# Two-part matmuls in half of the second layer, and tap products shared between three engines

## The edit

A set `CUT` of half units of the second layer is now split as in the first layer: 65 of 128 on a latent core and 40 on the context core. The normalised input `h1` and the conv result `y2T` are split too, by ScalarE and VectorE, in groups of four tiles. Of each four conv tiles, the second gets its tap products from ScalarE (31 scaled copies) and the fourth from GpSimd (one multiplication), both in one buffer `products_s`; VectorE still makes all sums. Several tiles move in memory, `gate1` is made five units later, and the ring's feeds of ScalarE and VectorE are spread over the conv tiles.

```diff
+H_GROUPS = (2, 3, 0, 1)
+SCALAR_TILE, POOL_TILE = 1, 3
-LATE += [(52, "gate1", 0), (53, "gate1", 1), (54, "gate1", 2), (55, "gate1", 3)]
+LATE += [(57, "gate1", 0), (58, "gate1", 1), (59, "gate1", 2), (60, "gate1", 3)]
+def split_halves(kd):
+    both = list(range(U_GLU)) + list(range(U_GLU + 2, U_GLU + 8)) + list(range(U_P + 4, W_UNITS))
+    both += list(range(U_P - (2 if kd.ctx else 6), U_P))
+    one = [] if kd.ctx else list(range(U_GLU + 8, U_P - 6, 2))
+    return sorted([2 * u + part for u in both for part in range(2)] + [2 * u for u in one])
+CUT = {kd: split_halves(kd) for kd in (C_KIND, L_KIND)}
...
-        def direct(n):
-            return n >= 2 * U_GLU
+        def direct(kd, n):
+            return n not in CUT[kd]
...
# sync_program: final_g is loaded later
-            feed(U_GLU + 4)
-            sp.wait_ge(w_used, half_used(2 * U_GLU - 1))
+            feed(U_P + 7)
+            sp.wait_ge(w_used, half_used(2 * U_P - 1))
...
# tensor_program, unit
-                        elif c == C_GLU:
+                        elif C_GLU <= c < C_GLU + 2 and direct(kd, n):
                             pe.wait_ge(h1_full, kt // 4 + 1)
+                        elif C_GLU <= c < C_GLU + 2:
+                            pe.wait_ge(h1_ready, H_GROUPS.index(kt // 4) + 1)
+                        elif c >= C_P and direct(kd, n):
+                            pe.wait_ge(y2_ready, kt // 4 + 1)
                         elif c >= C_P:
-                            pe.wait_ge(y2_ready, kt // 4 + 1)
+                            pe.wait_ge(y2l_ready, kt // 4)
...
# scalar_program
+            for i, g in enumerate(H_GROUPS):
+                feed(U_GLU + 3 + i)
+                act.wait_ge(h1_full, g + 1)
+                act.activation(h_hi[:, 4 * g:4 * g + 4], h1[:, 4 * g:4 * g + 4], ACT.Copy).then_inc(h1h_ready, 1)
+            feed(U_GLU + 12)
+            def tap_products(f):
+                if f // 4:
+                    act.wait_ge(products_used, f // 4 * 2)
+                rows = products_s[:, 0:kd.out * TAPS].rearrange("p (b a) -> p b a", a=TAPS)
+                for a in range(TAPS):
+                    c, t = PC_TAPS + f * TAPS + a, kd.before - TAPS // 2 + a
+                    last = act.activation(rows[:, :, a], uT[:, f, t:t + kd.out], ACT.Copy, scale=par[:, c:c + 1])
+                last.then_inc(products_ready, 1)
             for j in range(4):
+                u = U_GLU + 8 * (j + 1)
                 tanh_of(C_GLU + 2 * j + 1, 4 + j)
                 store_u(j)
+                feed(u + 6)
+                tap_products(4 * j + SCALAR_TILE)
+                feed(u + 8)
+                feed(min(u + 12, U_P - 6))
             for j in range(3):
+                if j == 2:
+                    feed(U_P - 2)
                 tanh_of(C_CZ + j, 8 + j)
+            feed(U_P)
...
+            for g in range(1, 4):
+                act.wait_ge(y2_ready, g + 1)
+                act.activation(y2_hi[:, 4 * g:4 * g + 4, 0:kd.out], y2T[:, 4 * g:4 * g + 4, 0:kd.out], ACT.Copy)\
+                    .then_inc(y2h_ready, 1)
+                feed(U_P + 4 * g + 4)
...
# vector_program, conv_tile
+                by_others = f % 4 in (SCALAR_TILE, POOL_TILE)
+                if by_others:
+                    dve.wait_ge(products_ready, f // 2 + 1)
+                    dve.tensor_reduce(convT[:, f, 0:out], rows, mybir.AxisListType.X, ALU.add).then_inc(products_used, 1)
+                else:
+                    dve.drain()
+                    dve.tensor_tensor(rows, moved, taps.unsqueeze(1).broadcast_to([P, out, TAPS]), ALU.mult)
+                    dve.drain()
+                    dve.tensor_reduce(convT[:, f, 0:out], rows, mybir.AxisListType.X, ALU.add)
...
-            u_after, z_after = ((0, 3, 6, 9), (11, 13, 14)) if kd.ctx else ((0, 4, 8, 12), (14, 15, 16))
-            for f in range(KT + 1):
...
+            for f in range(KT):
+                if f in (0, 3, 7, 11):
+                    glu((f + 1) // 4)
+                conv_tile(f)
+                u = U_GLU + 8 * (f // 4 + 1)
+                feed(min(u + (6, 8, 12, 12)[f % 4], U_P - 6))
+            for i in range(3):
+                if i == 2:
+                    feed(U_P - 2)
+                silu_gate(C_CZ + i, 8 + i, z_gate[:, i * N:(i + 1) * N])
+            feed(U_P)
...
+            for g in range(1, 4):
+                dve.wait_ge(y2h_ready, g)
+                dve.tensor_tensor(y2_lo[:, 4 * g:4 * g + 4, 0:out], y2T[:, 4 * g:4 * g + 4, 0:out],
+                                  y2_hi[:, 4 * g:4 * g + 4, 0:out].bitcast(F32), ALU.subtract).then_inc(y2l_ready, 1)
+                feed(U_P + 4 * g + (4 if g < 3 else 0))
             copies_to(VECTORS)
             for j in range(4):
+                feed(U_P + 13 + j)
                 bank = bank_of("gate1", j)
...
# gpsimd_program
+            for j in range(4):
+                f, tap0 = 4 * j + POOL_TILE, kd.before - TAPS // 2
...
+                prods = products_s[:, 0:kd.out * TAPS].rearrange("p (b a) -> p b a", a=TAPS)
+                pool.wait_ge(ut_ready, j + 1)
+                pool.wait_ge(products_used, 2 * j + 1)
+                pool.tensor_tensor(prods, moved, taps.unsqueeze(1).broadcast_to([P, kd.out, TAPS]), ALU.mult)\
+                    .then_inc(products_ready, 1)
```

More of the change, by code:

```diff
@@ L166, in hybrid_trunk @@
         convT = sb("conv_t", [P, KT, P])
+        area = ExitStack()
+        products_s = sb("products_s", [P, P * TAPS], F32, area)
+        area.close()
         qT = sb("q_t", [P, HEADS, P])
@@ L172, in hybrid_trunk @@
         bias = sb("bias", [P, B_HEADS, KEYS])
-        xs = sb("x_seq", [P, 2, D])
-        x, gate = xs[:, 0], xs[:, 1]
+        x = sb("x_rows", [P, D])
+        area = ExitStack()
+        h_lo = sb("h_lo", [P, KT, P], F32R, area)
+        area.close()
+        gate = sb("gate", [P, D])
+        xs = (x, gate)
         area = ExitStack()
         h1 = sb("h1", [P, KT, P], F32, area)
+        area.close()
+        area = ExitStack()
+        fing = sb("final_g", [P, D], F32, area)
         area.close()
@@ L188, in hybrid_trunk @@
         area = ExitStack()
-        fing = sb("final_g", [P, D], F32, area)
+        h_hi = sb("h_hi", [P, KT, P], F32R, area)
         area.close()
@@ L198, in hybrid_trunk @@
         uT = sb("u_t", [P, KT, C_KIND.columns], F32, area)
+        area.close()
+        area = ExitStack()
+        y2_hi = sb("y2_hi", [P, KT, P], F32R, area)
+        y2_lo = sb("y2_lo", [P, KT, P], F32R, area)
         area.close()
@@ L258, in hybrid_trunk, with split_before, hi_slot, hi_freed @@
         x_done = sem("x_updated"); h1_full = sem("h1_full")
-        u_done = sem("u_done"); ut_ready = sem("u_t_ready"); conv_done = sem("conv_done"); zeroed = sem("zeroed")
+        u_done = sem("u_done"); ut_ready = sem("u_t_ready"); products_ready = sem("products_ready"); products_used = sem("products_used"); conv_done = sem("conv_done"); zeroed = sem("zeroed")
         centred = sem("centred"); var_in = sem("squares_of_conv"); squares_in = sem("squares_summed"); ln_full = sem("ln_full"); lt_ready = sem("ln_tanh_ready")
         y2_ready = sem("y2_ready")
+        h1h_ready = sem("h1_hi_ready"); h1_ready = sem("h1_lo_ready"); y2h_ready = sem("y2_hi_ready"); y2l_ready = sem("y2_lo_ready")
         weighted = sem("weighted"); fin_rstd = sem("final_rstd_ready")
         fin_act = sem("final_done_by_scalar"); fin_dve = sem("final_done_by_vector"); y_sent = sem("y_sent")
-        def direct(n):
-            return n >= 2 * U_GLU
[L269 to L273, removed]
+        def direct(kd, n):
+            return n not in CUT[kd]
+        def split_before(kd, n):
+            return sum(i < n for i in CUT[kd])
+        def hi_slot(kd, n):
+            return split_before(kd, n) % SPLIT
         def half_used(n):
             return n + 1
[L279 to L285, removed]
+        def hi_freed(kd, n):
+            cut = split_before(kd, n)
+            return CUT[kd][cut - SPLIT] if cut >= SPLIT else None
+        def wait_lo(e, kd, n):
+            e.wait_ge(lo_ready, split_before(kd, n + 1))
         def half_of(buffer, i, n):
@@ L357, in sync_program @@
             if not kd.ctx:
-                sp.dma_start(xs[:, 1], x_seq[P:]).then_inc(xs_in[1], 16)
+                sp.dma_start(gate[:], x_seq[P:]).then_inc(xs_in[1], 16)
             feed(4)
@@ L435, in tokens_of @@
                     return seq_hi[:, t, kt], seq_lo[:, t, kt]
-                return y_hi[:, kt], y_lo[:, kt]
+                if c < C_GLU:
+                    return y_hi[:, kt], y_lo[:, kt]
+                if c < C_P:
+                    return h_hi[:, kt], h_lo[:, kt]
+                return y2_hi[:, kt, 0:kd.out], y2_lo[:, kt, 0:kd.out]
             def pair(u):
@@ L442, in pair @@
                     n = 2 * u + part
-                    wait_lo(pe, n)
+                    wait_lo(pe, kd, n)
                     pe.wait_ge(h_ready, n + 1)
@@ L446, in pair @@
```

(48 more changed lines are left out.)

## The computation

```python
def conv_mixer(h, w_in, dw, dw_b, ln_g, ln_b, w_out):
    a, g, z = jnp.split(h @ w_in, 3, axis=-1)             # w_in 2048 x 6144
    u = a * jax.nn.sigmoid(g)
    u = lax.conv_general_dilated(u, dw[:, None, :], ...)  # depthwise, 31 taps
    u = u + dw_b
    y = jax.nn.silu(layer_norm(u, ln_g, ln_b)) * jax.nn.silu(z)
    return y @ w_out                                      # w_out 2048 x 2048
# in the trunk
h = rms_norm(x, norm_g[layer]) * (1 + scale) + shift
x = x + gate * out
```

## The kernel as it stood

| | value |
|---|---|
| time, median of 3 | 697.5 us |
| profiled execution, its own time | 695.28 us |
| span of the page (a latent core) | 692.7 us |
| spans of cores 0, 2, 4, 6 | 693.2, 689.1, 692.1, 692.7 us |
| granted clock of cores 0, 2, 4, 6 | 0.949, 0.990, 0.983, 0.981 |
| busy: TensorE / VectorE / ScalarE / GpSimd | 634.6 / 392.2 / 227.0 / 2.7 us |
| core 6, 480 to 520 us: TensorE / VectorE busy, DMA | 40.0 / 36.7 us, 315 GB/s |
| core 6, 630 to 660 us: TensorE busy, DMA | 30.0 us, 397 to 422 GB/s |
| sum over taps L1223, latent core | 16 x 2.93 us |
| tap product and sum, context core | 4.29 us each |

### Its profile

The page is one execution under the profiler, slowest core; times in us unless marked ns, Lnnn a source line. Parts: engine busy times, 40 slices in busy tenths (PEclk is TensorE's granted clock), DMA queues, the critical chain, the costliest instruction groups (busy, mean ns, idle before and its releaser), DMA issues.

```text
span 692.7 us, 7405 instructions; the slowest of 8 cores (618.8 to 693.2 us)
## 1 busy us (share of the span) xinstructions
PE 634.6 (92%) x2758; PEld 372.4 (54%) x2758; DVE 392.2 (57%) x543; ACT 227.0 (33%) x350; POOL 2.7 (0%) x6
## 2 busy tenths in 40 slices
PE   0788888899999999889999997999999999989994
PEld 0455545588875667556666664544444444434331
DVE  1134324597777776775766665304988988362103
ACT  2231212454427755556656643100000010160002
POOL 0000000000000000000000000000000000000001
PEclk9999989999999999999999999999999999999998
DMA  7999999999999999999999999999988888969911
GB/s 227 422 413 422 419 411 419 422 420 419 377 421 419 388 422 423 420 397 317 338 334 339 345 415 404 418 421 420 308 294 306 284 285 308 305 244 423 409 53 41
DMA packets 34620, 247.20 MB, mean 357 GB/s; under 512 B 4016, under 2 KB 4016, under 8 KB 4880
## 3 DMA queue, kind: packets, MB, share of 16 engines
q1 hardware_dynamic: 34576, 246.64, 91.2%
HBM read 245.92 MB, written 0.70 MB: 356 GB/s over the span
## 4 chain that ended last, share of the span: by engine, by line
PE 81%; DMA 10%; DVE 3%; ACT 1%; issue 1%; SPq 1%; DVEq 1%; ACTq 0%
PE acc L489 32%; PE acc L494 9%; PE acc L496 9%; PE vec_acc L425 9%; PE acc L495 8%; DMA w_raw<-in_mods 8%; PE acc L451 2%; DMA w_raw<-in_weights 2%; PE side L601 2%; DVE w_lo L966 2%; PE side L621 2%; PE acc L452 1%; PE acc L453 1%; PE side L528 1%; PE side L515 1%
## 5 line engine op out<-in xcount | busy, mean ns | idle before, releaser
L966 DVE TENSOR_TENSOR w_lo<-w_raw,w_hi 128x1024 fp32r<-128x1024 f32 x136 | 160.6, 1222 | 57.4 <-ACT w_hi L727 53.4
L489 PE MATMUL acc<-w_raw,h 128*128 128x512 f32 x384 | 166.0, 593 | 0.0
L727 ACT ACTIVATE w_hi<-w_raw 128x1024 fp32r<-128x1024 f32 x136 | 136.7, 1050 | 60.2 <-DMA w_raw<-in_weights 50.2
L489 PEld LDWEIGHTS acc<-w_raw,h 128*128 128x128 f32 x384 | 72.5, 190 | 88.4 <-issue 88.0
L425 PE MATMUL vec_acc<-w_raw,cond_cols 128*32 128x512 f32 x672 | 87.0, 618 | 29.6 <-DMA w_raw<-in_mods 29.1
L494 PE MATMUL acc<-w_hi,seq_hi 128*128 128x512 f32 x224 | 92.7, 414 | 3.3 <-DVE w_lo L966 3.3
L496 PE MATMUL acc<-w_hi,seq_lo 128*128 128x512 f32 x224 | 88.7, 396 | 0.0
L495 PE MATMUL acc<-w_lo,seq_hi 128*128 128x512 f32 x224 | 88.3, 394 | 0.0
L494 PEld LDWEIGHTS acc<-w_hi,seq_hi 128*128 128x128 f32 x224 | 42.4, 189 | 30.1 <-issue 11.4
L489 PE MATMUL acc<-w_raw,y_t 128*86 128x512 f32 x128 | 56.1, 593 | 1.4 <-issue 1.4
L1221 DVE TENSOR_TENSOR products<-u_t,params 128x2666 f32<-128x2666 f32 x16 | 47.0, 2937 | 15.9 <-ACTq L898 14.3
(11 more groups left out here) (143 smaller groups left out, 521.2 us busy)
## 6 DMA issues: line engine op xcount, KB each, us to landing
w_raw<-in_weights SPq DMA_DIRECT2D x132, 1024.0 KB, 9.1
w_raw<-in_ada_w SPq DMA_DIRECT2D x64, 1024.0 KB, 9.2
w_raw<-in_mods SPq DMA_DIRECT2D x32, 1024.0 KB, 13.0
x_seq<-in_x_seq SPq DMA_DIRECT2D x2, 1024.0 KB, 6.1
bias<-in_biases SPq DMA_DIRECT2D x1, 1536.0 KB, 12.4
final_g<-in_final_g SPq DMA_DIRECT2D x1, 1024.0 KB, 13.8
cache_k_rows<-in_cache_k SPq DMA_DIRECT2D x1, 640.0 KB, 11.5
v<-in_cache_v SPq DMA_DIRECT2D x1, 640.0 KB, 12.8
```

The source lines that it names most:

```text
L489: end = pe.matmul(out, rows, half_of(raw, W_LOADS[u], n)[:, cols], start=(kt == 0), stop=(kt == KT - 1))
L727: act.activation(w_hi[:, hi_slot(n)], half_of(raw, i, n), ACT.Copy).then_inc(hi_ready, 1)
L966: dve.tensor_tensor(half_of(w_lo, i, n), half_of(raw, i, n), w_hi[:, hi_slot(n)].bitcast(F32), ALU.subtract).then_inc(lo_ready, 1)
```

## On the chip

Change in run time: +2.8%.

The kernel became slower: 717.62 us (median of 4 runs, 717.11 to 717.94) against 697.75 us, a ratio of 1.0279 with a 95% interval of 1.0246 to 1.0311. The forecast was 679 us, faster. The profiled execution has spans of 662.5 us on the context core (693.2 before) and of 715.3, 708.6 and 714.3 us on the latent cores (689.1, 692.1, 692.7 before). So the change gave the context core 31 us and took over 16 us from each latent core.

What follows compares the result with a forecast made beforehand. The prediction took TensorE's full-precision matmuls in the latent cores' second layer as the bound: 697.5 us, less 22 us from 65 split half units, plus 3 us of stalls, given as 679 us, range 670 to 690.

Steps and rivals of the forecast that it cites:

- TensorE bounds the latent cores, and a half unit in two parts takes 0.34 us less: Second layer, latent cores: TensorE sets the time; a half unit goes from 1.72 to 1.38 us, 22 us over 65.
- The halves give 14 us ahead of the projection: Second layer, latent cores: of 22 us saved by split half units, about 14 us fall before the output projection.
- 3 us of stalls, mostly in the last six units of the gate: End of the gate: 3 us charged because VectorE must make twelve parts after its last conv tile.
- The new engines' lengths: Conv tap products: ScalarE's 31 calls take 11 us per group of four tiles, GpSimd's product about 6.6 us.
- A group takes 26 to 28 us, a near tie with TensorE: Four conv tiles: 11 + 2.9 + 6.6 + 2.9 + about 3 us, beside 26 us of TensorE for eight units.
- The strongest way to be slower: ScalarE or GpSimd takes twice the estimate, about 705 us: Conv groups: each of four ends some 10 us late and TensorE waits for parts; slower was given 0.06.
- The context core ends before the latent ones: Context core: VectorE's conv loses eight products of 4.29 us, TensorE gains 0.34 us x 40, so it ends first.

## Looking back

### Why the prediction was wrong

**The main cause.** The prediction was 679 us and the kernel took 717.6 us, 20 us more than before. What made it slower than before is the tap product that was given to GpSimd. While GpSimd ran its product, VectorE's next instruction with two inputs in SBUF stood still: VectorE's own product took 8.02 us instead of 2.94 us, once in each group (four conv tiles, eight units of TensorE), TensorE waited 5 us for the weight part behind it, and after the first such wait its mean granted clock was 0.71 over 11 us. With the four products taken back from GpSimd and all else kept the kernel took 699.9 us, 17.7 us less, with every product at 2.94 us. In the traces these two kernels are 20.8 us apart, 17.2 us of it in three groups (108.9 against 91.7 us).

**The second error.** GpSimd explains 17.7 of the 38.6 us by which the forecast was missed. The other 20.9 us are there without it: 699.9 us instead of 679. The three groups with 12 split halves should have become 4.1 us shorter at 0.34 us each and became 6.6 us longer (91.7 against 85.1 us); the next stretch, up to the mean of the layer norm, has 12 more such halves and became 3.8 us longer (45.9 against 42.1 us). That is 18.6 of the 20.9 us.

**Point by point.**

- *TensorE bounds the latent cores, and a half unit in two parts takes 0.34 us less.* Right where VectorE had time. In the kernel that made the awaited part earlier, a pair of units with one split half followed the next after 6.54 us (490.64 to 497.18 us), against 2 x 3.43 = 6.86 us: 0.32 us. In the output projection, with 24 split halves, 8 us were foretold. Against 60.3 us before, the three latent cores gained 6.5 to 7.6 us in the change as made, and 8.1, 8.1 and 5.0 us with GpSimd's products taken back.
- *The halves give 14 us ahead of the projection.* This step failed, and is the second error. It took each saving of TensorE as a saving of time, though each needs 1.22 us of VectorE in the middle of its conv. With GpSimd out of the way VectorE has four sums, three products, four parts, a gate and the bias to do in a group, 27 us of busy time, and waits 2 to 3 us more for ScalarE. So a group took 29 to 31 us, longer than TensorE's 28.4 us of before, and TensorE waited 6.4 us for parts in the three groups. With no product shared at all and the halves split the kernel took 704.7 us, 6 us more than before.
- *3 us of stalls, mostly in the last six units of the gate.* Too small: the stretch that holds four of these units was 5.8 us longer than before in the change as made, and 3.8 us longer with GpSimd's products taken back.
- *The new engines' lengths.* GpSimd was estimated at 6.6 us and takes 5.4 us when undisturbed. ScalarE was estimated at 11 us per tile; its 31 calls overlap and take 8.15 us in all, and VectorE waits only about 2 us for it. Both estimates were on the cautious side, and the loss came all the same.
- *A group takes 26 to 28 us, a near tie with TensorE.* This step failed: 35.5 to 36.9 us. The sum put ScalarE's and GpSimd's times and two sums of VectorE one behind the other and let VectorE's two-input instructions run beside GpSimd's product at full speed. The 5 us in which one of them stood still were missing from it, and so was what follows: TensorE waits for the part behind it, and VectorE then waits 3.6 to 5.0 us for TensorE's transposes of the next group.
- *The strongest way to be slower: ScalarE or GpSimd takes twice the estimate, about 705 us.* The direction and the chain (VectorE's order, TensorE waiting for parts) were right, the cause was not: neither took twice as long. VectorE was held.
- *The context core ends before the latent ones.* Right: 662.5 us. It makes no part during its conv, so its product starts ahead of GpSimd's and stays at 4.29 us; GpSimd's takes 12.1 us, and the conv got shorter.

**Order decides who pays.** What turned a harmless overlap into a loss is the weight part between VectorE's sum and its product. The sum's end releases GpSimd; if VectorE's product comes at once it is first, and GpSimd waits (8.18 us instead of 5.42). If a part of 1.22 us comes between, GpSimd is in when the product arrives, and VectorE waits. With the products shared and no half split the kernel took 697.7 us, the time of before. With the halves split only outside the conv, and GpSimd still at its products, it took 686.2 us. So GpSimd's product alone costs nothing here; it costs 17.7 us where halves are split around it.

With one part ahead of it VectorE's product took 8.02 us, with none 2.94 us, and with two parts ahead the second part took 6.50 us and the product 2.94 us. With GpSimd started only after VectorE's product, it was the part behind the sum that took 3.7 us, and the kernel took 703.8 us. The Trainium skill, SBUF — State Buffer, section Who interferes with whom, states that a VectorE instruction with two SBUF inputs contends with a GpSimd instruction that reads SBUF, that one with a single input does not, and that "Issue order, not op shape, decides who blocks." The traces agree in all three: two-input instructions held for up to 5 us, the sum at 2.93 us beside GpSimd, and the roles changed with the order. Had the prediction used it with the diff, it would have seen that every product and every part falls under it.

**What is left open.** The 23.8 us of the three groups are 17.2 us of GpSimd and 6.6 us of VectorE's round. In these groups TensorE waited 19.9 us for parts in the change as made and 6.4 us with GpSimd's products taken back, 13.5 us of the 17.2. Its mean granted clock over them was 0.92 against 0.96, so the other 3.7 us are probably the low clock behind the waits; no run changed the clock alone. No kernel split halves during the conv with a shorter round of VectorE, so it was not shown that the 14 us can be had at all. Nor did any run split the 40 halves with all products left to VectorE, so what GpSimd and ScalarE add to the 686.2 us is not known.

### What to carry to other kernels

Before work goes to GpSimd, list VectorE's two-input SBUF instructions that can fall in its time: the first of them costs VectorE the rest of GpSimd's instruction if GpSimd started ahead of it, and costs only GpSimd if VectorE did. So let VectorE's long product start right at the event that releases GpSimd, and put sums over one input beside it, not subtractions of two. And a saving on the bounding engine that needs time of a second one has to be priced against the second engine's round, stage by stage: here 40 split halves, with the products shared, gave 11.6 us, and 25 more, beside VectorE's conv and right behind it, took it all back and more.

### What the runs showed of the hardware

- VectorE's two-input instruction and GpSimd's product don't run side by side, one stands still: 2.94 became 8.02 us, and 1.22 became 6.50 us, for a product of 5.4 us on GpSimd; a sum over one input stayed at 2.93 us.
- GpSimd's span in the profile contains the time in which it is held: the same product showed as 5.42, 6.30 and 8.18 us, according to what VectorE was doing when it started.
- TensorE's granted clock fell after a wait of 5 us: fp32r matmuls 0.43 us apart instead of 0.23 us at a granted clock of 0.50, the lower of the two levels (1.2 GHz), for the next 3 to 6 us of matmuls. The Trainium skill, TensorE: Matmul & The Clock Gate, section What's actually happening, says that the throttled state is the default and activity releases it; the stretches of 1.00 before the wait and 0.71 after it agree.
- ScalarE's small scaled copies (128x86) last 437 ns each but start every 0.25 us, so a row's mean says too much about a series of them.
